# Causal mask of a query's own block: GpSimd zeroes exponentials, TensorE's penalty products are left out

## The chip, the cores and the metric

The kernel runs on eight cores of one Trainium2 chip. Each core computes one element of the batch, with no traffic between cores. The metric is the device time of the slowest core in microseconds (us).

## The reference

One decoder layer: an input projection of x (2048 tokens, 1024 columns) to 5120 columns, three head groups (an mLSTM with four heads, a block-sparse causal attention with four heads, and an attention over 256 memory tokens with four heads), SiLU gates, an output projection and a layer norm. The change touches the block-sparse attention only. Cut to it:

```python
s_own = jnp.einsum('bhqd,bhkd->bhqk', q_c, k_own) * scale
s_own = jnp.where(kpos[None, :] <= qpos[:, None], s_own, -jnp.inf)
s_past = ...            # the scores of the chosen past blocks
p = jax.nn.softmax(jnp.concatenate([s_past, s_own], axis=-1), axis=-1)
out = p_past @ v_sel + p_own @ v_own
```

A block has 256 keys. Each query attends to its own block, causally, and to at most three past blocks.

## The kernel before

One list, PLAN, made by hand-weighted weaving in make_plan, sets the order of the work. Every engine walks through the same list and does its own part of each entry, in order, and waits on semaphores for the parts of the others. So an entry of an engine can't overtake an earlier one of the same engine.

The first half projects x and runs the mLSTM, in four tiles j of 512 tokens. The second half, here the attention, is made of four stretches T = 0 to 3, each for 512 queries. A stretch has first the items "m" (memory, 2 per head) and then, head by head, the items "w" (128 keys each, against up to 512 queries) and one "n". An item goes through three engines:

- scores(idx), entry "sc", TensorE: keys times queries into a PSUM bank, with a penalty product for unchosen blocks (esel, SELT) where T is 2 or 3. For own-block items, a further product ident x triA adds -30000 to the 128 columns on the diagonal, for keys later than the query.
- scores(idx) of ScalarE, L1007: the exponential of the bank into E[:, idx % 4], in bf16, with no maximum subtracted.
- values(idx), entry "pv", TensorE, L792: E times the values, 3 or 4 products of 129 columns, the last column being the sum.

When a head is done, VectorE divides and gates ("on", L1254 and L1262), TensorE transposes ("ot", L804), ScalarE copies (L1016). Between these the plan weaves in work of other parts: projections (L618, L624), the output projection of the stretch before (L835), and the row passes of the layer norm on VectorE (L1291 to L1312). "sc" runs two items ahead of "pv".

Own-block items are three for each head and T: two of kind "w" (n = 2T; 512 and 384 columns) and the "n" item, which holds two key tiles with 256 and 128 columns. There are 48 of them. T = 0 consists of nothing else but these and the memory items.

GpSimd walks through the same list. In the attention it had the rotations' last step for q (rotate, L1418, behind VectorE's L1111 to L1113), and the issue of weight and x loads (L1382). In T = 1 the list has the projection of q head 0 for the tile j = 2 just ahead of "sc" of the first own-block item of head 2. The one of q head 1 comes behind that head's third own-block "sc", the one of q head 2 ahead of head 3's first, and the one of q head 3 behind head 3's third. Between T = 1 and T = 2 lie the q tiles of j = 3. In T = 2 and T = 3 GpSimd has nothing to do.

Of the kernel before, what the change touches and what calls it, by code (L numbers as in the profile page):

```python
# [10 lines left out]
ALU = mybir.AluOpType  # L11
# [319 lines left out]
def build_nc(counts):  # L331
# [36 lines left out]
    with ExitStack() as es:  # L368
# [20 lines left out]
        def sb(name, shape, dt):  # L389
            return es.enter_context(nc.sbuf_tensor(name, shape, dt))  # L390
# [2 lines left out]
        ones32 = sb("ones32", [P, P], F32)  # L393
        U32 = sb("U32", [P, P], F32)
        triT = sb("triT", [P, P], BF16)
        triA = sb("triA", [P, P], BF16)
        esel = sb("esel", [P, 8, P], BF16)
        one1 = sb("one1", [P, 1], F32)
        eps1 = sb("eps1", [P, 1], F32)
# [75 lines left out]
        def sig(name, step=1):  # L475
            return Sig(nc, es, counts, name, step)
# [23 lines left out]
        km, top, gscore = sig("km"), sig("top"), sig("gscore")  # L500
        pv, rdn = sig("pv"), sig("rdn")
        lnv, lna = sig("lnv"), sig("lna")

        sl128 = [slice(i * P, (i + 1) * P) for i in range(16)]
        TWO_PI = 2.0 * np.pi
# [18 lines left out]
        def own_parts(idx):  # L524


            kind, T, h, n, half = ITEMS[idx]
            if kind == "m":
                return [(half, 0, (0, 1, 2, 3), False)]
            if kind == "n":  # L530
                return [(2 * n, 0, (2, 3), True), (2 * n + 1, 256, (3,), True)]
            if n == 2 * T:
                return [(2 * n, 0, (0, 1, 2, 3), True)] if half == 0 else [(2 * n + 1, 128, (1, 2, 3), True)]
            return [(2 * n + half, 0, (0, 1, 2, 3), False)]

        def score_columns(idx):
            parts = own_parts(idx)
# [52 lines left out]
        with nc.Block() as block:  # L590
            @block.tensor
            def _(pe):
# [144 lines left out]
                def scores(idx):  # L737
                    kind, T, h, n, half = ITEMS[idx]
                    b = BANK["s", idx]
                    qa = QA[T % 2]  # L740
                    acquire(b, ("s", idx))
                    if kind == "m":
                        w.wait_ge(*bank.is_free(("km", h, 0)))
                        w.wait_ge(*bank.is_free(("qc", h, T)))
                        mm = pe.matmul(ps[b][:], KMT[:, h, half * P:(half + 1) * P], QC[T % 2][:, h, :], start=True, stop=True)
                    elif kind == "w":
                        kc = 2 * n + half
                        w.wait_ge(*rot["q", h, T])
                        w.wait_ge(*rot["k", h, kc // 4])
                        w.wait_ge(*consts["last"])  # L750
                        selw = n < 2 * T and T >= 2
                        own = n == 2 * T
                        if T >= 2:
                            w.wait_ge(*bank.is_free(("sT", T, h)))
                        lo = own_parts(idx)[0][1]
                        mm = pe.matmul(ps[b][:, lo:512], KA[:, h, sl128[kc]], qa[:, h, lo:512], start=True, stop=not (selw or own))  # L756
                        if selw:
                            mm = pe.matmul(ps[b][:], esel[:, n, :], SELT[T % 2][:, h, :], start=False, stop=True)  # L758
                        if own:
                            mm = pe.matmul(ps[b][:, lo:lo + P], ident[:], triA[:], start=False, stop=T < 2)  # L760
                            if T >= 2:
                                mm = pe.matmul(ps[b][:, 256:512], esel[:, n, :], SELT[T % 2][:, h, 256:512], start=False, stop=True)
                    else:
                        w.wait_ge(*rot["k", h, n // 2])
                        w.wait_ge(*rot["q", h, T])
                        for hf in range(2):
                            lo, hi = 256 * hf, 256 + P * hf
                            pe.matmul(ps[b][:, lo:hi], KA[:, h, sl128[2 * n + hf]], qa[:, h, 256 + P * hf:512], start=True, stop=False)
                            mm = pe.matmul(ps[b][:, lo:lo + P], ident[:], triA[:], start=False, stop=True)
                    mm.then_inc(*bank.filled(("s", idx)))  # L770

                def values(idx):
                    kind, T, h, n, half = ITEMS[idx]
                    g = item_head(idx)
                    if idx == HEADS[g][0]:
                        acquire(BANK["o", g, 0], ("o", g, 0))
                        acquire(BANK["o", g, 1], ("o", g, 1))
                    w.wait_ge(*bank.is_free(("s", idx)))
                    w.wait_ge(*pads["va"])
                    for kc, lo, quarters, _ in own_parts(idx):  # L780
                        if kind == "m":
                            w.wait_ge(*bank.is_free(("vm", half, 0)))
                            w.wait_ge(*pads["vm"])
                            v = VM[:, kc, h, 0:129]
                        else:
                            w.wait_ge(*bank.is_free(("v", kc % 4, kc // 4)))
                            v = VA[:, kc, h, 0:129]
                        for k, quarter in enumerate(quarters):
                            b = BANK["o", g, quarter // 2]
                            o = quarter % 2 * 130  # L790
                            first, last = at_quarter(g, quarter)
                            mm = pe.matmul(ps[b][:, o:o + 129], E[:, idx % 4, lo + k * P:lo + (k + 1) * P], v, start=quarter % 2 == 0 and (idx, kc) == first, stop=quarter % 2 == 1 and (idx, kc) == last)  # L792
                            if quarter % 2 == 1 and (idx, kc) == last:
                                mm.then_inc(*bank.filled(("o", g, quarter // 2)))
                            elif kc == own_parts(idx)[-1][0] and quarter == 3:
                                mm.then_inc(*pv.inc(idx))
# [581 lines left out]
            def _(pool):  # L1378
# [41 lines left out]
                def m_copy(i, h):  # L1420
# [2 lines left out]
                    w.wait_ge(*bank.is_full(("num", i, h)))  # L1423
                    pool.tensor_copy(CBF[:, h, :, 0:257], C32[:, h, :, 0:257]).then_inc(*cbf.inc(i, h))  # L1424

                def gated_out(j, h):
                    for ec in range(2):
                        c = 2 * h + ec
                        w.wait_ge(*(tgd[j, h] if ec == 0 else bank.is_free(("tr", j, h))))
                        w.wait_ge(*bank.is_free(("zm", c, j)))  # L1430
                        pool.tensor_tensor(CATM[j % 2][:, c, :], TG[:, ec, :], CATM[j % 2][:, c, :], ALU.mult).then_inc(*outm.inc(j, h, ec))  # L1431
# [16 lines left out]
                load_weights(1)  # L1448
                load_x(1)
                load_weights(2)  # L1450
                for t in (ones32, one1, U32, triT, triA, esel):
                    pool.memset(t[:], 1.0).then_inc(*consts.inc("one", t.name))
                pool.memset(eps1[:], LN_EPS).then_inc(*consts.inc("eps"))
                w.wait_ge(*consts["eps"])
                band(U32[:], [[1, P]], 0)
                band(triT[:], [[1, P]], 0)
                band(triA[:], [[1, P]], 0)
                band(esel[:], [[1, 8], [0, P]], 0, ALU.is_equal)
                pool.memset(negm[:], 0.0).then_inc(*consts.inc("neg"))
                w.wait_ge(*consts["neg"])  # L1460
                pool.tensor_scalar(triA[:], triA[:], -1.0, 30000.0, ALU.add, ALU.mult).then_inc(*consts.inc("tri"))
                for j in range(4, 8):
                    pool.memset(negm[:].rearrange("p h (j r c) -> p h j r c", j=4, r=2)[:, :, j - 4, :, j:8], -1e30).then_inc(*(consts.inc("last") if j == 7 else consts.inc("neg", j)))
                pool.memset(C32, 0.0).then_inc(*pads.inc("C"))
# [4 lines left out]
                for ev in PLAN:  # L1469
                    kind, a = ev[0], ev[1:]  # L1470
                    if kind == "ldw":
                        load_weights(*a)
                    elif kind == "ldx":
                        load_x(*a)
                    elif kind == "pj" and a[3] == 3 and a[0] in ("q", "k"):
                        rotate(*a[0:3])
                    elif kind == "cb":
                        m_copy(*a)
                    elif kind == "tr":
                        gated_out(*a)  # L1480
                    elif kind == "kmb":
                        w.wait_ge(*bank.is_full(("vm", 1, 0)))
                        w.wait_ge(*bank.is_full(("tr", 3, 3)))
                        w.wait_ge(*outm[3, 3, 1])
                        pool.memset(SELT[0], 0.0).then_inc(*pads.inc("selt0"))
                        pool.memset(SELT[1], 0.0).then_inc(*pads.inc("selt"))
                    elif kind == "ldm":
                        w.wait_ge(*bank.is_full(("U", 11, 3)))
                        w.wait_ge(*halo[3])
                        load(d_mem, ("mem",), MEMT[:], memT_v)  # L1490
                        pool.memset(VM[:, :, :, 128:130], 1.0).then_inc(*pads.inc("vm"))
                    elif kind == "castwo":
                        load(d_wos, a, wob_d[:, 2 * a[0]:2 * a[0] + 2, :], w_out_v[:, 2 * a[0]:2 * a[0] + 2, :])
# [149 lines left out]
```

## Time and profile before

| | us |
|---|---|
| median of 3 runs | 739.7 |
| lowest and highest | 738.43, 743.7 |
| span of the profiled execution, slowest core (core 5) | 736.9 |
| spans of the other cores | 728.2 to 736.5 |
| busy: TensorE, VectorE, ScalarE, GpSimd | 655.8, 407.6, 407.1, 163.4 |

The span is read from the first to the last instruction of the core. The runs' times also hold what lies around it. Rows in the section below name an engine as PE (TensorE), DVE (VectorE), ACT (ScalarE), POOL (GpSimd), and L792 is line 792 of the kernel. "x4" is a group of four instructions that followed each other, and the brackets give the idle time ahead and what ended it. Matmuls overlap: the time shown for one is longer than its share of the engine.

### The profile page before, as it was taken

Reading aid. Unit: us, or ns where it says so; the run is one execution under the profiler, and the core shown is the slowest. Engines: PE = TensorE matmul, PEld = TensorE weight load, DVE = VectorE, ACT = ScalarE, POOL = GpSimd, SP = SyncE. Lnnn points to the kernel's source line nnn. Section 1 sums busy time; section 2 is a strip of 40 time slices with the busy share of each in tenths; the row PEclk is TensorE's granted clock in tenths of the full one; section 3 lists DMA queues with packets and bytes.
Section 4 is the critical chain, followed back from the end, with each engine's and each line's share of the span. In section 5 each row is a group of like instructions: output and inputs, shape, how many; then the busy total and the mean of one; then the engine's idle time right before and its main releaser. Section 6 shows DMA issues by size and latency. Waiting matters only on the chain.

```text
span 736.9 us, 14166 instructions; the slowest of 8 cores (728.2 to 736.9 us)
## 1 busy us (share of the span) xinstructions
PE 655.8 (89%) x4464; PEld 361.3 (49%) x4464; DVE 407.6 (55%) x952; ACT 407.1 (55%) x716; POOL 163.4 (22%) x201
## 2 busy tenths in 40 slices
PE   5999999899999989879987689989767998999896
PEld 5545556455655645535533345544333554555442
DVE  5213667997668659885733237754110445533457
ACT  0356447455767585413579954433799543656500
POOL 8001213383226324653352000023000000000000
PEclk9999999999999999898999989999999999999999
DMA  9954427439885478699149983244101121311132
GB/s 107 144 103 58 58 28 133 58 47 178 135 109 95 87 92 109 81 203 167 38 62 289 257 134 115 93 137 65 23 1 35 52 86 58 115 59 59 58 143 85
DMA packets 46983, 72.93 MB, mean 99 GB/s; under 512 B 6592, under 2 KB 37568, under 8 KB 45760
## 3 DMA queue, kind: packets, MB, share of 16 engines
q0 software_dynamic: 37552, 36.18, 37.0%
q1 hardware_dynamic: 9360, 35.85, 14.6%
q8 instruction: 39, 0.64, 0.3%
q14 instruction: 32, 0.26, 0.1%
HBM read 93.52 MB, written 18.87 MB: 153 GB/s over the span
## 4 chain that ended last, share of the span: by engine, by line
PE 63%; DVE 10%; ACT 10%; issue 8%; DMA 7%; POOL 2%; DVEq 0%; ACTq 0%; POOLq 0%
PE ps L624 20%; PE ps L835 14%; DMA arena<-w_in 5%; PE ps L618 4%; PE ps L792 4%; PE ps L635 3%; PE ps L756 3%; ACT L900 2%; DMA arena<-w_kv 2%; PE ps L758 2%; ACT L1007 2%; PE ps L723 1%; PE ps L711 1%; ACT arena L1007 1%; ACT arena L999 1%
## 5 line engine op out<-in xcount | busy, mean ns | idle before, releaser
L624 PE MATMUL ps<-arena 128*128 128x512 bf16 x896 | 238.6, 388 | 2.2 <-DVE arena L1180 1.6
L1007 ACT ACTIVATE arena<-ps 128x512 bf16<-128x512 f32 (+1 forms) x176 | 99.4, 579 | 69.3 <-PE ps L758 28.2
L835 PE MATMUL ps<-arena 128*128 128x512 bf16 x512 | 129.7, 387 | 2.6 <-ACT arena L1016 2.0
L624 PEld LDWEIGHTS ps<-arena 128*128 128x128 bf16 x896 | 83.3, 100 | 60.6 <-issue 9.9
L618 PE MATMUL ps<-arena 128*128 128x512 bf16 x384 | 106.7, 390 | 5.5 <-DMA arena<-w_in 2.7
L792 PE MATMUL ps<-arena 128*128 128x129 bf16 x672 | 66.6, 220 | 13.9 <-ACT arena L1007 12.3
L792 PEld LDWEIGHTS ps<-arena 128*128 128x128 bf16 x672 | 50.7, 98 | 52.2 <-issue 21.1
L835 PEld LDWEIGHTS ps<-arena 128*128 128x128 bf16 x512 | 48.7, 99 | 52.4 <-issue 8.3
L1418 POOL TENSOR_TENSOR arena<-arena 128x512 bf16<-128x512 f32 x32 | 40.6, 1268 | 138.1 <-DVE arena L1113 138.1
L1190 DVE SCALAR_TENSOR_TENSOR arena<-arena,ps 128x257 f32<-128x257 f32 x120 | 52.4, 479 | 21.7 <-PE ps L711 20.5
L1291 DVE SCALAR_TENSOR_TENSOR arena<-arena,ps 128x512 f32<-128x512 f32 x32 | 21.9, 685 | 72.2 <-PE ps L835 72.2
L1254 DVE RECIPROCAL arena<-ps 128x2 f32<-128x2 f32 x64 | 9.1, 165 | 95.1 <-PE ps L792 95.0
L966 ACT CAST arena<-ps 128x512 bf16<-128x512 f32 x64 | 37.1, 587 | 41.7 <-PE ps L689 33.9
L1424 POOL CAST arena<-arena 128x514 bf16<-128x514 f32 x60 | 37.7, 629 | 87.4 <-PE ps L723 79.0
L921 ACT CAST arena<-ps 128x512 bf16<-128x512 f32 (+1 forms) x60 | 34.7, 580 | 35.5 <-PE ps L624 28.9
L756 PE MATMUL ps<-arena 128*128 128x512 bf16 (+1 forms) x128 | 47.9, 374 | 4.0 <-ACT arena L1007 2.3
L618 PEld LDWEIGHTS ps<-arena 128*128 128x128 bf16 x384 | 34.6, 99 | 33.2 <-issue 9.8
L900 ACT ACTIVATE arena<-ps 128x512 bf16<-128x512 f32 x64 | 37.9, 597 | 18.9 <-PE ps L624 11.1
L1431 POOL TENSOR_TENSOR arena<-arena 128x512 bf16<-128x512 f32 x32 | 36.6, 1164 | 27.4 <-DVE arena L1232 27.4
L1382 POOL DMA_DIRECT2D arena<-w_in x23 | 20.8, 907 | 90.2 <-PE ps L624 54.7
L999 ACT ACTIVATE arena<-arena 128x256 bf16<-128x256 f32 x64 | 33.2, 591 | 10.8 <-DVE arena L1222 6.3
L982 ACT COPY arena<-ps 128x257 f32<-128x257 f32 x64 | 23.7, 371 | 26.8 <-PE ps L723 22.9
(157 smaller groups left out, 1003.9 us busy)
## 6 DMA issues: line engine op xcount, KB each, us to landing
arena<-w_in POOLq DMA_DIRECT2D x19, 1024.0 KB, 11.2
arena<-x SPq DMA_DIRECT2D x16, 512.0 KB, 3.5
arena<-xT POOLq DMA_DIRECT2D x7, 1024.0 KB, 23.5
y<-arena SPq DMA_DIRECT2D x14, 512.0 KB, 2.7
wob_s<-w_out POOLq DMA_DIRECT2D x8, 512.0 KB, 11.6
catm_s<-arena SPq DMA_DIRECT2D x4, 1024.0 KB, 9.2
arena<-wob_s SPq DMA_DIRECT2D x1, 4096.0 KB, 23.7
arena<-catm_s SPq DMA_DIRECT2D x4, 1024.0 KB, 5.5
```

What stands on the lines that cost most here:

```text
L618: mm = pe.matmul(ps[b][:], X[j % 2][:, kc, sl128[c]], WR[sl][:, kc, :], start=kc == 0, stop=kc == 7)
L624: mm = pe.matmul(ps[b][:], WR[sl][:, kc, cs], X[xslot(kind, j)[1]][:, kc, :], start=kc == 0, stop=kc == 7)
L756: mm = pe.matmul(ps[b][:, lo:512], KA[:, h, sl128[kc]], qa[:, h, lo:512], start=True, stop=not (selw or own))
L792: mm = pe.matmul(ps[b][:, o:o + 129], E[:, idx % 4, lo + k * P:lo + (k + 1) * P], v, start=quarter % 2 == 0 and (idx, kc) == first, stop=q ...
L835: mm = pe.matmul(ps[b][:], src, WO[:, kc, half * 512:(half + 1) * 512], start=kc == 0, stop=kc == 15)
L900: act.activation(out=dst, in_=src[:], func=AF.Silu).then_inc(*bank.freed(key))
L966: act.copy(dst, src).then_inc(*bank.freed(("U", i, u)))
L999: act.activation(out=HN[:, ci, :], in_=TOT[:, tot_slot(4 * j + ci, h), 0:256], func=AF.Identity, scale=RSTD[:, n:n + 1], bias=NMR[:, n:n + ...
L1007: act.activation(out=E[:, idx % 4, lo:hi], in_=ps[BANK["s", idx]][:, lo:hi], func=AF.Exp, scale=SC128).then_inc(*bank.freed(("s", idx)))
L1190: dve.scalar_tensor_tensor(C32[:, h, dc, 0:257], C32[:, h, dc, 0:257], WX[i // 4 % 2][:, 48 + n:49 + n], ps[BANK["D", i, h, dc]][:, 0:257] ...
L1418: pool.tensor_tensor(dst, RT1, RT2, ALU.add).then_inc(*rot.inc(*key))
L1424: pool.tensor_copy(CBF[:, h, :, 0:257], C32[:, h, :, 0:257]).then_inc(*cbf.inc(i, h))
```

## The change

The penalty products of own-block items are left out, with their matrix triA. Instead GpSimd runs one affine_select for each own-block item: it zeroes, in E, the elements whose key is later than the query, in the 128 columns on the diagonal (two blocks of 128 columns for "n"). It waits for the exponential, and values(idx) now also waits for the select (semaphore tri). GpSimd does this at its "sc" entry in the list.

```diff
@@ scores(idx), TensorE @@
-                        mm = pe.matmul(ps[b][:, lo:512], ..., start=True, stop=not (selw or own))
+                        selo = own and T >= 2
+                        mm = pe.matmul(ps[b][:, lo:512], ..., start=True, stop=not (selw or selo))
...
-                        if own:
-                            mm = pe.matmul(ps[b][:, lo:lo + P], ident[:], triA[:], start=False, stop=T < 2)
-                            if T >= 2:
-                                mm = pe.matmul(ps[b][:, 256:512], esel[:, n, :], SELT[T % 2][:, h, 256:512], start=False, stop=True)
+                        if selo:
+                            mm = pe.matmul(ps[b][:, 256:512], esel[:, n, :], SELT[T % 2][:, h, 256:512], start=False, stop=True)
...
                         for hf in range(2):
-                            pe.matmul(ps[b][:, lo:hi], ..., start=True, stop=False)
-                            mm = pe.matmul(ps[b][:, lo:lo + P], ident[:], triA[:], start=False, stop=True)
+                            mm = pe.matmul(ps[b][:, lo:hi], ..., start=True, stop=True)
@@ values(idx), TensorE @@
                     w.wait_ge(*bank.is_free(("s", idx)))
+                    if is_own(idx):
+                        w.wait_ge(*tri[idx])
@@ GpSimd @@
+                def causal(idx):
+                    if ITEMS[idx][0] == "n":
+                        blocks = E[:, idx % 4, :].rearrange("p (f q) -> p f q", f=2)[:, :, 0:P]
+                        pattern = [[0, 2], [1, P]]
+                    else:
+                        lo = score_columns(idx)[0]
+                        blocks = E[:, idx % 4, lo:lo + P]
+                        pattern = [[1, P]]
+                    w.wait_ge(*bank.is_free(("s", idx)))
+                    pool.affine_select(out=blocks, in_=blocks, pattern=pattern, compare_op=ALU.is_ge, fill=0.0, base=0, channel_multiplier=-1).then_inc(*tri.inc(idx))
...
-                band(triA[:], [[1, P]], 0)
...
-                pool.tensor_scalar(triA[:], triA[:], -1.0, 30000.0, ALU.add, ALU.mult).then_inc(*consts.inc("tri"))
...
+                    elif kind == "sc" and is_own(a[0]):
+                        causal(*a)
```

## Rows read from the trace of the kernel before

**Rows 1.** The head of the page.

```profile
span 736.9 us, 14166 instructions; the slowest of 8 cores (728.2 to 736.9 us)
```

**Rows 2.** Busy time by stretch, T = 0 to 3: length, engines (instructions), PEclk, DMA.

```profile
384.50:425.00 40.50, 28.65 (x211) 14.72 (x209) 11.56 (x49) 38.42 (x52) 6.95 (x7) 0.99 0.99 257
425.00:490.00 65.00, 61.98 (x414) 33.03 (x414) 40.00 (x86) 30.54 (x58) 5.69 (x6) 0.95 0.46 116
...
546.00:622.00 76.00, 67.05 (x468) 35.65 (x466) 25.31 (x66) 49.43 (x76) 0.00 (x0) 0.98 0.17 56
622.00:697.00 75.00, 71.76 (x568) 42.16 (x568) 32.13 (x74) 45.17 (x84) 0.00 (x0) 1.00 0.20 71
```

**Rows 3.** The chain of waits in T = 1: start, time on the chain, what.

```profile
473.69 0.06 PE ps L760
```

**Rows 4.** Groups of instructions of GpSimd, by shape: busy us, mean ns of one.

```profile
L1385 POOL TENSOR_SCALAR_AFFINE_SELECT esel<-esel 128x1024 bf16<-128x1024 bf16 x1 | 1.1, 1097 | 0.0
...
L1385 POOL TENSOR_SCALAR_AFFINE_SELECT triT<-triT 128x128 bf16<-128x128 bf16 x1 | 0.3, 298 | 0.0
```

**Rows 5.** Timeline, T = 1, head 2's first own-block item: start us, us, instruction.

```profile
473.15 1.24 ACT L1007 ACTIVATE arena<-ps 128x512 bf16<-128x512 f32 x2
...
475.74 0.68 DVE L1113 TENSOR_TENSOR arena<-ps,arena 64x512 f32<-64x512 f32 x1
475.81 0.39 PE L792 MATMUL ps<-arena 128*128 128x129 bf16 x4
...
476.63 1.26 POOL L1418 TENSOR_TENSOR arena<-arena 128x512 bf16<-128x512 f32 x1 [50.12 <-DVE arena L1113]
...
478.07 0.69 DVE L1111 TENSOR_TENSOR arena<-ps,arena 128x512 f32<-128x512 f32 x1 [1.65 <-POOL arena L1418]
```

**Rows 6.** Timeline, the end of T = 0.

```profile
422.83 0.49 ACT L1007 ACTIVATE arena<-ps 128x384 bf16<-128x384 f32 x1
...
423.46 0.33 PE L792 MATMUL ps<-arena 128*128 128x129 bf16 x3 [2.28 <-ACT arena L1007]
...
424.31 1.28 ACT L900 ACT_TABLE_LOAD   x1 [0.51 <-PE ps L618]
```

**Rows 7.** Timeline, the start of T = 2, head 0's own-block items.

```profile
566.26 0.33 PE L792 MATMUL ps<-arena 128*128 128x129 bf16 x3 [0.51 <-ACT arena L1007]
...
568.77 1.02 PE L835 MATMUL ps<-arena 128*128 128x512 bf16 x4 [0.66 <-ACT arena L900]
```

**Rows 8.** Timeline, the end of T = 3.

```profile
695.63 0.73 PE L792 MATMUL ps<-arena 128*128 128x129 bf16 x10
...
697.31 0.22 DVE L1254 RECIPROCAL arena<-ps 128x2 f32<-128x2 f32 x2
```

**Rows 9.** Timeline, at the start, in T = 1 and in T = 3.

```profile
13.51 1.70 POOL L1385 TENSOR_SCALAR_AFFINE_SELECT U<-U 128x128 f32<-128x128 f32 x1
...
13.83 1.22 DVE L1318 TENSOR_TENSOR arena<-arena 128x1024 bf16<-128x1024 f32 x1
...
462.57 0.98 ACT L1007 ACTIVATE arena<-ps 128x512 bf16<-128x512 f32 x2
...
463.58 1.28 DVE L1312 SCALAR_TENSOR_TENSOR arena<-arena 128x1024 f32<-128x1024 f32 x1 [0.53 <-DVE arena L1307]
...
464.72 0.39 PE L792 MATMUL ps<-arena 128*128 128x129 bf16 x4
...
662.55 1.04 ACT L1007 ACTIVATE arena<-ps 128x512 bf16<-128x512 f32 x2 [0.34 <-PE ps L762]
663.08 1.28 DVE L1312 SCALAR_TENSOR_TENSOR arena<-arena 128x1024 f32<-128x1024 f32 x1 [0.17 <-DVE arena L1307]
...
664.16 0.39 PE L792 MATMUL ps<-arena 128*128 128x129 bf16 x4
...
666.28 0.33 PE L792 MATMUL ps<-arena 128*128 128x129 bf16 x3
```

**Rows 10.** Busy time and granted clock, from the end of T = 1.

```profile
488.00:496.00 8.00, 6.08 (x42) 2.73 (x40) 3.72 (x11) 1.07 (x2) 2.17 (x2) 0.79 0.44 99
```

More of the change, by code:

```diff
@@ L395, in build_nc @@
         triT = sb("triT", [P, P], BF16)
-        triA = sb("triA", [P, P], BF16)
         esel = sb("esel", [P, 8, P], BF16)
@@ L502, in build_nc @@
         lnv, lna = sig("lnv"), sig("lna")
+        tri = sig("tri")
         sl128 = [slice(i * P, (i + 1) * P) for i in range(16)]
@@ L534, in own_parts, with is_own @@
             return [(2 * n + half, 0, (0, 1, 2, 3), False)]
+        def is_own(idx):
+            kind, T, h, n, half = ITEMS[idx]
+            return kind == "n" or (kind == "w" and n == 2 * T)
         def score_columns(idx):
@@ L755, in scores @@
                         lo = own_parts(idx)[0][1]
-                        mm = pe.matmul(ps[b][:, lo:512], KA[:, h, sl128[kc]], qa[:, h, lo:512], start=True, stop=not (selw or own))
+                        selo = own and T >= 2
+                        mm = pe.matmul(ps[b][:, lo:512], KA[:, h, sl128[kc]], qa[:, h, lo:512], start=True, stop=not (selw or selo))
                         if selw:
                             mm = pe.matmul(ps[b][:], esel[:, n, :], SELT[T % 2][:, h, :], start=False, stop=True)
-                        if own:
-                            mm = pe.matmul(ps[b][:, lo:lo + P], ident[:], triA[:], start=False, stop=T < 2)
-                            if T >= 2:
-                                mm = pe.matmul(ps[b][:, 256:512], esel[:, n, :], SELT[T % 2][:, h, 256:512], start=False, stop=True)
+                        if selo:
+                            mm = pe.matmul(ps[b][:, 256:512], esel[:, n, :], SELT[T % 2][:, h, 256:512], start=False, stop=True)
                     else:
@@ L767, in scores @@
                             lo, hi = 256 * hf, 256 + P * hf
-                            pe.matmul(ps[b][:, lo:hi], KA[:, h, sl128[2 * n + hf]], qa[:, h, 256 + P * hf:512], start=True, stop=False)
-                            mm = pe.matmul(ps[b][:, lo:lo + P], ident[:], triA[:], start=False, stop=True)
+                            mm = pe.matmul(ps[b][:, lo:hi], KA[:, h, sl128[2 * n + hf]], qa[:, h, 256 + P * hf:512], start=True, stop=True)
                     mm.then_inc(*bank.filled(("s", idx)))
@@ L1450, in _ @@
                 load_weights(2)
-                for t in (ones32, one1, U32, triT, triA, esel):
+                for t in (ones32, one1, U32, triT, esel):
                     pool.memset(t[:], 1.0).then_inc(*consts.inc("one", t.name))
```

## The prediction

> **What bounds the kernel now.** I read the page's head first, then the busy time by stretches, then the chain of waits and the merged timeline around the places that the change touches. The span is 736.9 us [rows 1]. TensorE is the busiest engine over the whole of it, but that is an average over stretches with different limits. So the reader should split it by the attention stretches T = 0 to 3, in which all edits that can matter lie [rows 2]. In T = 0 (384.5 to 425) ScalarE is busy 38.4 of 40.5 us and TensorE only 28.7: ScalarE sets the pace there. In T = 1 (425 to 490) TensorE is busy 62.0 of 65.0, in T = 2 67.1 of 76.0, and in T = 3 71.8 of 75.0: there TensorE sets the pace, except for the first 20 us of T = 2, where it still waits for ScalarE. GpSimd has nothing to compute in T = 2 and 3 and very little in T = 1, so its capacity is not the question. What counts is when its answer comes.
>
> The view that decides this is the distance between the end of the exponential of an own-block item and the first value product (L792) that reads it. For the 48 own-block items I paired them in the timeline. The smallest distance is 0.14 us, in five items: the last exponential of T = 0 ends at 422.83 + 0.49 = 423.32, and its product starts at 423.46 [rows 6]. A usual one in T = 3 is 663.15 to 664.16, 1.0 us [rows 9]. T = 1 and 2 mostly have 2 to 3. The reader should see that this distance is the only room in which GpSimd can hide.
>
> **What is removed.** Four penalty products per head and T (L760 twice, L769 twice), 64 in all, 16 in each stretch. One shows as 219 ns in the list of instructions, but they overlap. In the chain of waits, where only the advance counts, one takes 0.06 us [rows 3], by the spacing of starts 0.055. All 64 are worth 3.5 us. In T = 0 ScalarE sets the pace: 0. In T = 1: 16 x 0.055 = -0.88. In T = 2 the first head still lies where ScalarE leads: 12 x 0.055 = -0.66. In T = 3: -0.88. Gain: 2.42 us. The three set-up instructions for triA on GpSimd run before 18 us, long ahead of their first reader in the attention: 0.
>
> **What is added: duration.** 48 affine selects in bf16 on 128 partitions. A 128x128 one takes 298 ns, a 128x1024 one 1097 ns [rows 4], so (1097 - 298) / 896 = 0.89 ns for an element more. 32 of the 48 have 128 columns: 0.30. The other 16 have 256: 0.41 (an estimate from the two rows, between ends 0.30 and 1.10).
>
> **What is added: the way there and back.** The trace has no wait of GpSimd for ScalarE. The nearest rows are GpSimd behind VectorE: 475.74 + 0.68 = 476.42 to 476.63, 0.21 us. VectorE behind GpSimd: 476.63 + 1.26 = 477.89 to 478.07, 0.18 us [rows 5]. So a value product can start 0.21 + 0.30 + 0.18 = 0.69 us behind its exponential, 0.80 us with 256 columns. With 0.14 each way (TensorE behind ScalarE [rows 6]) it is 0.58; with twice the hops, 1.1. I take 0.69 and 0.80, since the rows with GpSimd in them are the nearer. Of the 48 distances nine lie under 0.80, and those of T = 3 mostly at 1.0 to 1.3, so only the upper end would cost more: 0.1 to 0.2 for each head of T = 3.
>
> **Short distances, one by one.** (a) In T = 0 two items with 0.14 come well before the last one. TensorE loses 0.6 there, but afterwards waits 2.28 us for ScalarE anyway [rows 6]: 0. (b) The last item of T = 0: +0.66. Nothing absorbs it. Behind it TensorE's last zc product releases ScalarE, which already waits for it now (0.51 us idle ahead of 424.31 [rows 6]), and T = 1 starts behind ScalarE's copy. (c) Two items at the start of T = 2 have 0.14 too. Behind the first, TensorE already waits 0.51; behind the second, it waits 0.66 for ScalarE before the first output product [rows 7]. Both delays (0.55 and 0.66) fit in: 0. (d) The last item of T = 3 has 0.45. The ten last value products run from 695.63 to 696.36, and VectorE comes to their reciprocal only at 697.31, being busy until then [rows 8]; 0.35 late is still in time: 0.
>
> **GpSimd's queue.** GpSimd works in the order of the plan, so an affine select stands behind whatever the plan puts before it. In T = 1 the rotation of q head 0 (L1418) is ahead of the first own-block item of head 2. It starts at 476.63, because VectorE first does its two row passes and three multiplies, and ends at 477.89. The product that needs the select starts at 475.81 today, though its exponential was done by 473.8 [rows 5]. After the change: 477.89 + 0.28 (back-to-back GpSimd instructions overlap by 0.02 or so) + 0.18 = 478.35. That is +2.54 us in a stretch where TensorE leads. Behind the waiting product stands the rest of TensorE's list, so the q tiles, VectorE's next rotations and the weight load of GpSimd that comes behind them: nothing catches this up. The other three rotations of q in T = 1 end before the select behind them is needed. The one weight load that GpSimd issues amid T = 0 now comes behind a select, some us later; its tile is read only in the second half of T = 1, over 50 us on: 0.
>
> **The shared port.** At 13.51 a GpSimd select of 128x128 f32 starts, and at 13.83 a VectorE product with both inputs in SBUF. The select takes 1.70 us, to 15.21: it is stopped until VectorE's ends at 15.05, although it had begun first [rows 9]. In the attention VectorE's row passes (L1307, L1312, 1.28 us each) are of this kind. Two selects of the 48 fall on one with too little room behind it. In T = 3: exponentials end by 663.59 (the first by 663.15), VectorE holds from 663.08 to 664.36, then 0.30 + 0.18 = 664.84 against 664.16: +0.68, by the rows. In T = 1: the select starts at 463.38, VectorE comes at 463.58, holds to 464.86, then the rest and 0.18, about 465.14 against 464.72: +0.42 [rows 9]. The Trainium skill (SBUF — State Buffer, "Who interferes with whom") says that VectorE with two SBUF inputs and a GpSimd instruction that reads SBUF block each other, and that the one issued first keeps the pair for its whole duration. The trace agrees on the block and not on who wins. By that rule the sum would be 0.42 us smaller.
>
> **Sum.** -2.42 + 0.66 + 2.54 + 0.42 + 0.68 = +1.88 us. The profiled execution has a span of 736.9, so 738.8. The runs' median is 739.7, 2.8 above that span, so 741.6.
>
> **Rivals.**
> A, the forecast, +1.9, 741.6: 50%.
> B, the forecast and a slower clock. TensorE then stands still for 2.5 us at 476. The stretch 488 to 496, with TensorE busy 6.08 of 8, has a granted clock of 0.79 [rows 10]: part of it at 1.2 GHz instead of 2.4, (1 - 0.79) x 8 = 1.7 us. That would give 743.3. Against it: T = 0 has more such waits (28.7 us busy of 40.5) and a granted clock of 0.99 [rows 2]. 20%.
> C, no wait behind the rotation, because VectorE comes to it sooner: 1.88 - 2.54 = -0.7, 739.0. Against it: the order and the 0.8 us between product and rotation are the same on all eight cores. 15%.
> D, everything hides (short hops, no port): -2.4, 737.3. 5%. The gain can't exceed 3.5 us, 0.5%, so no case is faster by over 1%, unless the runs scatter.
> E, slower by more than 1%, one mechanism: the select is slow here as it was at 13.51. At 1.70 us for each, the three selects of a head in T = 3 queue up: 663.36 + 3 x 1.70 + 0.18 = 668.64 against the third product at 666.28 [rows 9], 2.4 us for each of four heads, 9.4. The last head of T = 1 adds 2.7, the one behind the rotation 1.4, T = 0 and 2 some 3: with the forecast's 1.9 about 758. It passes 1% (7.4 us) from about 1.2 us for a select. For it: one row of 1.70. Against it: three bf16 rows under 0.30, and VectorE's two-input work fills only 10 us of a stretch. 8%.
>
> **Range and chances.** About 1% (7 us) is what a measurement of this kernel can tell from no change. The range holds A to D with 1 us of scatter below and B with twice the hops above (four heads of T = 3 at up to 0.4, and 1 to 2 of scatter): 737.5 to 746.5. The likeliest case alone: 740 to 743.5. Faster by over 1%: 0.02. Slower by over 1%: E and part of an unknown, 0.11. Within: 0.87.
>
> **What would show it.** Right: L760/L769-type products gone and T = 3 a little shorter between its first and last exponential except around 663; a wait of about 2.5 us of L792 for GpSimd in T = 1 behind the first L1418; selects of 0.30 and 0.41, a few of them stretched to 1.3 or more beside L1307/L1312; the end of T = 0 0.66 later. Wrong: selects near 1 us, waits of L792 for GpSimd in every head of T = 3, or no wait behind the rotation.

## The result and the profile after

| | before | after |
|---|---|---|
| median of 5 runs, us | 740.7 | 746.3 |
| ratio, 95% interval | | 1.0075 (1.0046 to 1.0103) |
| mean span of the eight cores, us (before: the three sets of runs taken beside the experiments) | 734.1 to 734.6 | 738.7 |
| mean granted clock of TensorE in these runs | 0.975 to 0.976 | 0.971 |

The kernel became slower by 5.6 us, 0.75%. That lies in the range on record (737.5 to 746.5), at its upper edge, and within the 1% that was the likeliest class. The likeliest time, 741.6, was 4.7 us too low. Of these 1.0 came from the kernel before, whose median rose from 739.7 to 740.7 with two more runs, and 3.7 from the change itself, +5.6 where +1.9 was forecast.

The head of the page after, the slowest core, answers to [rows 1]:

```profile
span 743.9 us, 14179 instructions; the slowest of 8 cores (734.6 to 743.9 us)
## 1 busy us (share of the span) xinstructions
PE 653.6 (88%) x4400; PEld 357.7 (48%) x4400; DVE 407.3 (55%) x952; ACT 406.9 (55%) x716; POOL 181.2 (24%) x246
...
L1439 POOL TENSOR_SCALAR_AFFINE_SELECT arena<-arena 128x128 bf16<-128x128 bf16 (+1 forms) x48 | 18.5, 389 | 244.3 <-ACT arena L1011 243.6
```

TensorE has 64 matmuls less and GpSimd 18.5 us of selects more, and the span is longer. So busy time does not explain it; waits must. Busy time by stretch for T = 0 to 3 of the kernel after (the same columns as [rows 2], the borders moved with the work):

```profile
386.00:427.10 41.10, 29.28 (x195) 14.56 (x193) 11.63 (x49) 38.49 (x52) 10.96 (x19) 0.95 0.93 236
427.10:495.50 68.40, 62.99 (x398) 32.77 (x398) 40.00 (x86) 30.51 (x58) 10.44 (x18) 0.93 0.51 121
554.00:629.50 75.50, 64.92 (x454) 34.30 (x451) 25.55 (x67) 49.36 (x76) 4.72 (x12) 1.00 0.17 57
629.50:705.90 76.40, 72.84 (x552) 41.73 (x552) 32.03 (x73) 44.90 (x84) 4.93 (x12) 0.98 0.20 70
```

T = 1 stands out: 65.0 us became 68.4. The waits of TensorE for GpSimd name the place (a list of who waited for whom: total us, times, longest):

```profile
PE ps L796 <- POOL arena L1439: 8.8, 7, 2.5
```

And the timeline of T = 1 answers to [rows 5]; line numbers are those of the kernel after (L1422 is the rotation, L1439 the select, L796 the value product):

```profile
477.57 0.68 DVE L1117 TENSOR_TENSOR arena<-ps,arena 64x512 f32<-64x512 f32 x1
478.47 1.26 POOL L1422 TENSOR_TENSOR arena<-arena 128x512 bf16<-128x512 f32 x1 [10.57 <-DVE arena L1117]
479.69 0.90 POOL L1439 TENSOR_SCALAR_AFFINE_SELECT arena<-arena 128x128 bf16<-128x128 bf16 x3
480.12 0.39 PE L796 MATMUL ps<-arena 128*128 128x129 bf16 x4 [2.53 <-POOL arena L1439]
```

Three selects wait for the rotation, and the value product waits 2.53 us for the first of them. Right behind it the granted clock falls (same columns as [rows 10]):

```profile
476.00:480.00 4.00, 1.59 (x12) 0.73 (x10) 2.23 (x4) 1.20 (x3) 1.53 (x3) 1.00 0.33 131
480.00:484.00 4.00, 3.88 (x17) 1.84 (x18) 2.07 (x3) 0.60 (x1) 0.59 (x2) 0.65 0.64 215
484.00:488.00 4.00, 4.00 (x27) 2.11 (x26) 1.47 (x6) 2.03 (x4) 1.26 (x1) 0.92 0.42 178
```

The clock fell from 2.4 to 1.2 GHz for part of 480 to 488, with TensorE always busy. It cost (1 - 0.65) x 4 + (1 - 0.92) x 4 = 1.7 us. Before the change no core had such a slow stretch between 470 and 485. After it seven of the eight have one.

To see where the whole difference sits, I matched each TensorE product that both kernels run with itself and took the change in the time between two of them, as a mean over the six cores whose traces are complete. One execution of each kernel, borders by the time of before, in us; e2, e5 and e10 are experiments of the next section:

| stretch of before | after | e2 (no mask) | e5 | e10 |
|---|---|---|---|---|
| 60 to 384.5, untouched code | +1.6 | -1.2 | +2.0 | -0.4 |
| 398 to 430, second half of T = 0 | +0.8 | 0.0 | +0.1 | 0.0 |
| 430 to 475.5 | -0.5 | -0.6 | -0.4 | -0.5 |
| 475.5 to 478.5, the rotation | +3.8 | +0.2 | +0.2 | +4.4 |
| 478.5 to 575, rest of T = 1 to start of T = 2 | +0.1 | 0.0 | +0.8 | -0.1 |
| 575 to 621, T = 2 | -0.7 | -0.7 | -0.7 | -0.7 |
| 621 to 640, T = 2 to T = 3 | +0.4 | 0.0 | +0.5 | +0.3 |
| 640 to 695, T = 3 | -0.15 | -0.9 | -0.15 | -0.15 |
| 695 to 728, last part | +0.6 | +0.4 | +0.4 | +0.7 |

The first row is scatter, as nothing is changed in it: a single execution tells less than 2 us there, while the rows inside T = 2 and T = 3 repeat to 0.05 and the one inside T = 1 to 0.2.

### The profile page after: what moved, and what is told of

It is laid out like the page before. It is cut to its first block, busy times and chain, and to the rows that moved or that the text cites. A ratio compares the mean times of both kernels' runs of the same rounds, so it can differ in the third digit from the quotient of the medians.

```text
span 743.9 us, 14179 instructions; the slowest of 8 cores (734.6 to 743.9 us)
## 1 busy us (share of the span) xinstructions
PE 653.6 (88%) x4400; PEld 357.7 (48%) x4400; DVE 407.3 (55%) x952; ACT 406.9 (55%) x716; POOL 181.2 (24%) x246
## 4 chain that ended last, share of the span: by engine, by line
PE 65%; DVE 11%; ACT 9%; issue 8%; DMA 5%; POOL 2%; DVEq 0%; ACTq 0%; POOLq 0%
PE ps L628 20%; PE ps L839 13%; PE ps L622 5%; PE ps L796 4%; PE ps L639 4%; DMA arena<-w_in 3%; PE ps L761 3%; DMA arena<-w_kv 2%; PE ps L763 2%; ACT L904 2%; ACT L1011 2%; PE ps L727 1%; PE ps L715 1%; ACT arena L1011 1%; DVE arena L1117 1%
## 5 line engine op out<-in xcount | busy, mean ns | idle before, releaser
L796 PE MATMUL ps<-arena 128*128 128x129 bf16 x672 | 67.4, 222 | 19.0 <-POOL arena L1439 8.8
L796 PEld LDWEIGHTS ps<-arena 128*128 128x128 bf16 x672 | 51.1, 99 | 59.9 <-issue 29.3
L1439 POOL TENSOR_SCALAR_AFFINE_SELECT arena<-arena 128x128 bf16<-128x128 bf16 (+1 forms) x48 | 18.5, 389 | 244.3 <-ACT arena L1011 243.6
L1422 POOL TENSOR_TENSOR arena<-arena 128x512 bf16<-128x512 f32 x32 | 40.6, 1268 | 99.7 <-DVE arena L1117 89.7
L970 ACT CAST arena<-ps 128x512 bf16<-128x512 f32 x64 | 37.1, 587 | 40.5 <-PE ps L693 32.0
```

Of the source, the lines that this page charges most:

```text
L970: act.copy(dst, src).then_inc(*bank.freed(("U", i, u)))
L1422: pool.tensor_tensor(dst, RT1, RT2, ALU.add).then_inc(*rot.inc(*key))
```

## The experiments

"Ratio" is against runs of the kernel before on the same chip, with the 95% interval.

**e1: the rotation behind the select.** Only GpSimd's list is changed.

```diff
-                    elif kind == "pj" and a[3] == 3 and a[0] in ("q", "k"):
+                    elif kind == "pj" and a[3] == 3 and a[0] in ("q", "k") and a[0:3] != ("q", 0, 2):
                         rotate(*a[0:3])
...
                         causal(*a)
+                        if ITEMS[a[0]] == ("w", 1, 2, 2, 0):
+                            rotate("q", 0, 2)
```

> The changed kernel, with one entry of GpSimd's list moved: the rotation of q head 0 (tile 2) comes behind the select of head 2's first own-block item in T = 1, not ahead of it. Theory S (the stall behind the rotation, 2.5 us, and a stretch of slower TensorE clock right behind it, 1.5 to 1.7 us, make up most of the loss): the wait of 2.5 us and the slow stretch at 480 both vanish, about -4 us against the changed kernel, 742 us, ratio to before about 1.002. Rival P (the loss is many short waits for selects, at the end of T = 0 and in T = 3): the time stays at 745 to 746, since only one wait goes. Rival Q (the slow stretch has another cause than the stall): 743.7, with the slow stretch still there.

Measured: ratio 1.0003 (0.9975 to 1.0032), mean span of the cores 734.8 against 738.7 of the change: 3.9 us less. No core has a slow stretch there any more. So theory S holds against P and Q: one wait and the clock behind it are worth some 4 us of the mean span, of the 4.1 to 4.6 that the change cost there. One thing was missed: the rotation now stands ahead of the next item's select, and 0.37 us of waiting is left, at the value product of the second item:

```profile
473.57 0.33 PE L804 MATMUL ps<-arena 128*128 128x129 bf16 x3 [0.37 <-POOL arena L1447]
```

**e2: no mask at all.** Products and selects both left out.

```diff
-                    if is_own(idx):
+                    if by_select(idx):      # always false
                         w.wait_ge(*tri[idx])
...
-                    elif kind == "sc" and is_own(a[0]):
+                    elif kind == "sc" and by_select(a[0]):
                         causal(*a)
```

> The 64 penalty products are left out and no select takes their place, so later keys of a query's own block are not masked. It measures the gain term alone. The prediction's sum gives -2.4 us (0 in T = 0, -0.9, -0.7, -0.9): 738.3 us, ratio 0.997. Rival: the products lie in gaps that TensorE has anyway, or leaving them out moves a slow-clock stretch: ratio 1.000 or above.

Measured: 0.9987 (0.9960 to 1.0014); mean span of the cores 732.9 against 734.6, -1.7 us. The table has the gain where the sum had it: -0.7 in T = 2 (16 x 0.055 = 0.88 less the first head), -0.9 in T = 3. In T = 1, 0.22 of the 0.88 is given back in the row of 475.5, since TensorE, which comes sooner, waits there for VectorE's multiply; the kernel before had no such wait:

```profile
473.38 0.38 PE L769 MATMUL ps<-arena 128*128 128x512 bf16 x1 [0.26 <-DVE arena L1125]
```

The total falls short of -2.4. The granted clock, 0.9729 against 0.9751, may be where it went; see below.

**e3: products and selects.**

```diff
+                        if by_product(idx):      # every own-block item, selects kept
+                            mm = pe.matmul(ps[b][:, lo:lo + P], ident[:], triA[:], start=False, stop=not selo)
```

> Penalty products and selects both: the changed kernel with the 64 products put back. It measures the cost term alone. Theory S with the gain term of the sum: 2.4 us above the changed kernel, 748.5 to 749, ratio about 1.010, with the same wait behind the rotation. Rival: the products cost nothing, so that it stands level with the changed kernel at 746.

Measured: 1.0058 (1.0030 to 1.0087), mean span 739.8 against 734.6: +5.2, and 1.2 above the change, not 2.4. The wait behind the rotation is 2.31 us on all eight cores, 0.22 less than the change's 2.53, which is what TensorE's four products ahead of it take. The size lies halfway between the expectation and its rival, and the ratios, 1.0058 against 1.0075 for the change, have the other order with intervals that overlap. So the price of the products can't be read from e3's total. Its trace has it: T = 3 (640 to 695) is 0.7 longer in e3 than in the change, and so is T = 2.

**e4: selects in T = 2 and 3 only.**

```diff
+        def by_select(idx): ... return is_own(idx) and T >= 2
+        def by_product(idx): ... return is_own(idx) and T < 2
```

> Selects in T = 2 and 3, penalty products in T = 0 and 1. Theory S: what is left of the sum is -0.7 in T = 2 and -0.9 + 0.7 in T = 3, so 739.8 us, ratio 0.999, with no stall and no slow stretch at 480. Rival P: the waits of T = 3 (8 to 10 of them, short) cost 2 us or more, ratio 1.003 or above.

Measured: 0.9990 (0.9958 to 1.0022), mean span 734.6 against 734.6. P is wrong: TensorE's waits for selects in T = 3 are not the loss. By the ratio S is right; by the mean span its gain of 0.9 us is missing, as in e5 below.

**e5: T = 0 by products, and the rotation behind the third select.** The edit is that of e4 with T >= 1, and that of e1 with the head's item "n".

> Penalty products in T = 0, selects in T = 1 to 3, and the rotation of q head 0 (tile 2) behind the third select of head 2. By the terms as the traces now show them: T = 1 -0.9, T = 2 -0.7, T = 3 -0.9 and +0.7 for the select that VectorE's row pass holds up, together -1.7 us, ratio 0.998, and no wait for a select beside the rotation. Rival (selects have a further cost that only shows in the total): level with before or above, ratio 1.000 or more.

Measured: 1.0002 (0.9985 to 1.0018), mean span 734.15 against 734.14. The wait beside the rotation is gone. VectorE's multiply ends at 476.24 + 0.68 = 476.92 and the rotation follows by 0.21 us, as before the change, so the three selects ahead of it do not hold it up:

```profile
476.24 0.68 DVE L1130 TENSOR_TENSOR arena<-ps,arena 64x512 f32<-64x512 f32 x1
...
476.58 0.41 POOL L1452 TENSOR_SCALAR_AFFINE_SELECT arena<-arena 128x256 bf16<-128x256 bf16 x1 [1.27 <-ACT arena L1024]
477.13 1.27 POOL L1435 TENSOR_TENSOR arena<-arena 128x512 bf16<-128x512 f32 x1
```

The expected 1.7 us did not come. In the table the terms of T = 2 and T = 3 are there (-0.7, and -0.15 for -0.9 + 0.7), and T = 1 has -0.4 + 0.2 by 478.5 where -0.9 was expected: 0.22 goes to the wait for VectorE as in e2, and the row also holds some slow clock. The rival was right on the total. What stands beside it is a lower granted clock: 0.9716 as a mean over 12 runs and 8 cores, against 0.9753 over 26 runs of before. (0.9753 - 0.9716) x 735 = 2.7 us of TensorE time at most.

**e6 and e7: a wait without the rotation.** e5 with small memsets of GpSimd, each waited for, ahead of the select of head 2's first own-block item; seven and ten.

```diff
+                    if ITEMS[idx] == ("w", 1, 2, 2, 0):
+                        for k in range(7):       # e7: 10, e10: 13
+                            pool.memset(idle_t[:], 0.0).then_inc(*idl.inc(k))
+                            w.wait_ge(*idl[k])
```

> The kernel of e5 with seven small memsets of GpSimd, each waited for, ahead of the select of head 2's first own-block item in T = 1, so that TensorE waits about 1.3 us there with no rotation in the way. Theory S1 (the slow clock stretch follows a wait of any such length): +1.3 for the wait and +1.4 for the clock against e5, with the slow stretch right behind on 6 or 7 of the cores. Rival S2 (it needs a longer wait): +1.3 alone, no slow stretch between 470 and 485.

> As e6 with ten memsets, a wait of about 2.4 us, as long as the one behind the rotation but with VectorE and the rotation on time. Theory S (the wait and not the rotation makes the slow clock): +2.4 and +1.4 against e5, slow stretch behind the wait on 6 or 7 cores. Rival Q (the slow stretch comes with the rotation or with another load): +2.4 alone.

Measured: TensorE waits 0.85 and 1.82 us, shorter than meant, since a memset here takes 0.31 and not 0.38. None of the 16 cores has a slow stretch behind it. e6 stands at 1.0026 (1.0001 to 1.0051) and e7 at 1.0021 (1.0004 to 1.0039); the mean span of e7 is 1.4 above e5, that of e6 0.2 below it, so its 0.85 us does not show in the total, within the scatter of the mean spans. S2 is borne out by the traces: at these lengths no slow stretch follows. The length behind the rotation, 2.53 us, was not reached, so e7 could not decide between S and Q.

```profile
472.40 0.39 PE L811 MATMUL ps<-arena 128*128 128x129 bf16 x4 [1.82 <-POOL arena L1458]
```

**e10: thirteen memsets.**

> The kernel of e5 with thirteen waited-for memsets of GpSimd ahead of the select of head 2's first own-block item in T = 1. Seven gave a wait of about 0.6 us and ten one of about 1.6, both with no slow clock behind them, so thirteen should give about 2.5, as long as the one behind the rotation, without the rotation. Theory L (the length of TensorE's wait decides): the slow stretch comes back on 6 to 8 of the cores, +2.5 and +1.4 against e5. Rival R (what the rotation delays, VectorE's next work, decides): +2.5 alone, none of the cores slow there.

Measured: 1.0066 (1.0044 to 1.0088), mean span 738.7 against 734.2 of e5: +4.5. (The waits of e6 and e7 are 0.85 and 1.82 us in the traces, where the expectation has 0.6 and 1.6.) A core's wait, and the clock of the same core behind it:

```profile
476.76 0.39 PE L811 MATMUL ps<-arena 128*128 128x129 bf16 x4 [2.78 <-POOL arena L1458]
```

```profile
472.00:476.00 4.00, 1.98 (x14) 0.89 (x12) 2.62 (x4) 1.57 (x4) 2.46 (x13) 1.00 0.33 131
476.00:480.00 4.00, 3.23 (x15) 1.65 (x16) 0.96 (x2) 0.60 (x1) 2.33 (x5) 0.67 0.90 313
480.00:484.00 4.00, 4.00 (x24) 1.90 (x23) 2.58 (x8) 1.68 (x3) 1.27 (x1) 0.90 0.19 80
```

All eight cores have the slow stretch. So theory L: the wait makes it, with no rotation in the way (here the rotation comes after the selects). The DMA load in the slow stretch is no rival: in e7 the same core has a DMA share of 0.87 from 474 to 478, behind its wait, at a granted clock of 1.00. 2.78 + 1.7 = 4.5 matches the difference to e5, although the mean granted clocks of the two, 0.9704 and 0.9716, are only 0.9 us apart. It also rebuilds the change's loss at this place out of its parts: +4.4 in the table's row of the rotation, against +3.8.

**e8: row passes with one operand in SBUF.** The output y is left unnormalised in it.

```diff
-                    dve.scalar_tensor_tensor(xr, xr, MV4[:, k, 0:1], LNG, ALU.subtract, ALU.mult).then_inc(*lnv.inc("g", i))
+                    dve.bn_stats(STX[:, 0:6], xr[:, 0:512])
+                    dve.bn_stats(STX[:, 6:12], xr[:, 512:1024]).then_inc(*lnv.inc("g", i))
```

> The changed kernel, whose two row passes per row on VectorE (two operands in SBUF, 1.28 us each) are replaced by two batch-norm statistics of 512 columns (one operand, 0.69 us each), so VectorE is busy as long but y isn't normalised. Theory (two operands in SBUF hold GpSimd's select up): none of the 384 selects of the eight cores takes over 0.5 us, against 24 in the changed kernel, and T = 3 has no wait for a select at its second head. Rival (any VectorE work or the DMAs of the row hold it up): about 24 long selects remain.

Measured, one execution: the 48 selects of a core, min/median/max in ns, for the change and then for e8.

```profile
L1439 POOL TENSOR_SCALAR_AFFINE_SELECT arena<-arena x48: 286/293/1342, 401.9 to 704.4; 128x128 bf16<-128x128 bf16 x32, 128x256 bf16<-128x256 bf16 x16
```

```profile
L1451 POOL TENSOR_SCALAR_AFFINE_SELECT arena<-arena x48: 286/292/413, 395.9 to 692.1; 128x128 bf16<-128x128 bf16 x32, 128x256 bf16<-128x256 bf16 x16
```

Over eight cores, 24 of 384 selects were above 0.5 us in the change, and every one of them overlaps a row pass that had begun before it. In e8 it is none, and T = 3 (640 to 695) is 0.9 us shorter than before, as in e2, against 0.15 in the change. The theory holds. TensorE's longer wait beside the rotation stays 2.53 us in e8, with the slow clock on all eight cores, so it has nothing to do with the port.

**e9: selects in T = 0 only.**

> Selects in T = 0 only, penalty products in T = 1 to 3. It measures the T = 0 term. The sum has 0 for the 16 products and +0.66 for the last item, through ScalarE: ratio 1.001, and in the trace the stretch from the middle of T = 0 to the first output product 0.5 to 0.7 longer than before, more in total if a slow clock stretch joins it. Rival (ScalarE has room that the chain does not show): 0.

Measured: 1.0030 (1.0009 to 1.0050), mean span 736.2 against 734.2. In the trace the second half of T = 0 is 0.5 us longer. The rest of the 2 us lies in no stretch that repeats; the granted clock is lower here too, 0.9734 against 0.9758 (0.0024 x 735 = 1.8 us at most).

**e11: products also for the head of T = 3 that meets the row pass.** e5 with `(T, h) != (3, 1)` added to the condition of the selects.

> The kernel of e5, with penalty products also for head 1 of T = 3, whose first select meets VectorE's row pass. By the intervals of the trace: -0.73 for the wait that goes and +0.22 for four products that come back, so 0.5 us under e5, ratio to before 0.999 to 1.000. Theory (slow clock stretches took the rest of e5's gain, 1.6 more for each core than before): they stay, and the total stays within 1 us of before. Rival (the missing gain sat in T = 3): 2 us under before, ratio 0.997.

Measured: 1.0013 (0.9987 to 1.0039), mean span 734.6. The interval around that head is 0.5 us shorter than in e5, as expected; the total is level with before, the clock is 0.9709. No kernel of the study is shown to be faster than before.

## Why the prediction was right or wrong

**Right, with its size.** The gain: 0.055 us for a product, -0.7 in T = 2, -0.9 in T = 3. (In T = 1 its 0.88 holds in the change, where TensorE waits for the select anyway; e2 and e5 give 0.22 of it back.) The durations of the selects: 0.29 and 0.41 against 0.30 and 0.41. The wait behind the rotation: 2.53 against 2.54, on all eight cores. That agreement is closer than its parts: the way from GpSimd to TensorE was 0.04 us shorter than assumed, and TensorE stood ready 0.06 us earlier against the rotation. It also holds that the two short distances at the start of T = 2 and the one at the end of T = 3 cost nothing. And the row pass of T = 3, here in the kernel after:

```profile
671.76 1.28 DVE L1316 SCALAR_TENSOR_TENSOR arena<-arena 128x1024 f32<-128x1024 f32 x1 [0.17 <-DVE arena L1311]
```

```profile
671.89 2.05 POOL L1439 TENSOR_SCALAR_AFFINE_SELECT arena<-arena 128x128 bf16<-128x128 bf16 x3 [14.09 <-ACT arena L1011]
...
673.34 0.39 PE L796 MATMUL ps<-arena 128*128 128x129 bf16 x4 [0.57 <-POOL arena L1439]
```

The select was worked out at +0.68. The matched products around this head (660 to 668 in the time of before) are +0.51 against -0.22 in e2, so +0.73.

**Right in kind, a term off in size.** The way there and back at the end of T = 0. 0.21 and 0.18 were taken from VectorE's rows; ScalarE to GpSimd takes 0.12 (424.85 to 424.97) and GpSimd to TensorE 0.14 (425.38 to 425.52). So 0.67 instead of 0.80 for 256 columns, and the end of T = 0 costs 0.67 - 0.14 = 0.53 instead of 0.66 (e9: 0.5):

```profile
424.36 0.49 ACT L1011 ACTIVATE arena<-ps 128x384 bf16<-128x384 f32 x1
424.97 0.41 POOL L1439 TENSOR_SCALAR_AFFINE_SELECT arena<-arena 128x256 bf16<-128x256 bf16 x1 [3.42 <-ACT arena L1011]
425.52 0.33 PE L796 MATMUL ps<-arena 128*128 128x129 bf16 x3 [2.28 <-POOL arena L1439]
```

**Wrong: the T = 1 row pass, +0.42.** It came to 0. The select starts 0.08 us sooner than assumed, at 465.36, and takes 0.29, while VectorE's pass starts at 465.64. The next item's select, from 465.74, is the one that is held up, to 1.34 us, and its product starts only at 468.73, 1.65 us after it:

```profile
465.36 1.72 POOL L1439 TENSOR_SCALAR_AFFINE_SELECT arena<-arena 128x128 bf16<-128x128 bf16 x2 [8.30 <-ACT arena L1011]
465.64 1.28 DVE L1316 SCALAR_TENSOR_TENSOR arena<-arena 128x1024 f32<-128x1024 f32 x1 [0.53 <-DVE arena L1311]
```

The row at 13.51 [rows 9] had made me take a select that begins first as held up. The attention does not test that: the first select has ended (465.36 + 0.29) just as the pass begins, on all eight cores. By the Trainium skill (SBUF — State Buffer, "Who interferes with whom"), where the one that is issued first keeps the shared ports, this term is 0, as it came out, but these rows do not show who would win a real overlap. They leave the row at 13.51 as the only one on that, against the rule. e8 agrees with what the same section says of the cause, that two SBUF inputs of VectorE contend with GpSimd's reads: none of 384 selects is held up beside a single input.

**Wrong: the slow clock as a rival and not as a term of the sum.** This is the step that failed most. B had 20%, with T = 0 as the argument against: its TensorE is busy 28.7 of 40.5 us and the granted clock there was 0.99. That argument stopped the row one stretch too early. T = 0 ends at 425 with TensorE busy for only 1.61 of the 4 us from 420 to 424, and the clock falls right behind it, in the kernel before as well:

```profile
420.00:424.00 4.00, 1.61 (x16) 0.90 (x14) 0.33 (x3) 3.76 (x5) 0.00 (x0) 1.00 1.22 193
...
424.00:432.00 8.00, 6.42 (x24) 2.45 (x23) 1.12 (x5) 5.43 (x7) 1.75 (x2) 0.57 0.84 125
```

All eight cores of the kernel before are below 1.00 from 424 to 432, so T = 0 was evidence for B. Behind one wait of 2.5 us in a stretch that is otherwise full, seven of eight cores drop (6 of 8 in e3, 8 of 8 in e8 and e10). The term is +1.5 on the mean of the cores (7/8 of 1.7). A part of it is not new time: the slow stretch between 486 and 495 from which the price was taken [rows 10] stands on five cores before and, at 497 to 499, on three after. With the full term and the corrected terms: -2.4 + 0.53 + 2.53 + 0 + 0.73 + 1.5 = +2.9.

**Luck.** The measured 746.3 lies 0.2 us inside the range. The upper end of the range was B, 743.3, with 3.2 us more for hops between engines of twice the length and for scatter. The slow clock of B came, but the hops came out shorter than assumed. The room meant for them was filled by a part that is not explained and by the 1.0 us that the kernel before itself moved, so that the time still fell into the range is luck.

**What stays open.** Measured are +4.1 to +4.6 in the mean span (738.7 against 734.1 to 734.6) and +5.6 in the slowest core. e1, e2, e4, e5, e7, e9 and e11 show the same kind of remainder with no slow stretch between 470 and 485: the sum of their terms, each with its measured size, is below the change in mean span by 0.5 to 2.4 us, and in all of them the mean granted clock is lower than that of before (0.971 to 0.973 against 0.975 to 0.976), by more than the scatter of the runs. The two go roughly together. In e2 0.5 us is missing at a clock lower by 0.0022 (1.6 us at most), in e5 1.5 us at 0.0037 (2.7), in e11 2.4 us at 0.0049 (3.6). e6, whose clock is the closest to before (0.9738 against 0.9753), has one of the smaller remainders, some 0.7 us. So slower clock elsewhere is the likely place of the missing time. It is argued and not shown, since nothing was run that moves that clock alone.

Why the clock is lower isn't known. In the profiled executions one place stands out: between 690 and 710 three cores have a slow stretch before and six after. But e9, whose code there is that of before, has it on seven, so the one execution of before may just have had few. Whether leaving products out leads to more slow stretches, or small shifts of time between engines do, wasn't told apart.

## What to carry to other kernels

An engine that has nothing to do still takes its work in order. Before a step is moved to it, look at what stands ahead in its queue at each place, and price the wait by the end of that instruction and not by the step's own duration: 0.3 us of work cost 2.5 here. Then price what TensorE does after a long wait as a term of its own, and where an order can be exchanged (e1, e5), do it first. When a slow clock is weighed as a rival, look at the stretch behind the waits and not only at the one that holds them. Taking 64 small products off the busiest engine was worth 0.3% at best, and the places where the select came late took back more than that.

## What the runs showed of the hardware

- A wait of TensorE amid full work: behind 0.85 and 1.82 us none of 16 cores had a slow stretch; behind 2.31 us 6 of 8, behind 2.53 us 7 of 8 and 8 of 8, behind 2.78 us 8 of 8. The place and the work behind it are the same, and 0.85, 1.82 and 2.78 us come from kernels that differ only in the number of memsets, so there the wait is what differs.
- GpSimd's select of 0.29 us takes up to 1.34 us beside a VectorE operation with two SBUF operands that began 0.1 to 0.4 us earlier, and keeps its 0.29 and 0.41 beside one with a single operand.
- From the end of one engine's instruction to the start of the one that waits for it: 0.12 us from ScalarE to GpSimd and 0.14 from GpSimd to TensorE, about the 0.14 from ScalarE to TensorE [rows 6], while VectorE to GpSimd takes 0.21.
